# Decoder layer on 8 cores: the next head's projections one step later in the attention stage, and a later wait for the second output bank

### Which function is being tuned?

```python
q, k = rms_norm(q, q_norm_g), rms_norm(k, k_norm_g)       # per head, over its 128 channels
gate = q . mean_block(k)                                  # past blocks of 256 keys
sel  = top3(gate)                                         # causal own block + top 3 past blocks
p    = softmax(q . k * 128 ** -0.5 over own and selected blocks)
y    = p @ v
```

### What does the change do?

All projections of the next head but the last, and all the sum products but the last, move by one chunk. The wait for the second output bank is made just before the first product that writes it, instead of ahead of the first PV product of the block.

```diff
 SEQ = [(ti, g) for ti in range(2) for g in range(4)]
-QK1_AT = {n: k for k, n in enumerate((2, 6, 10, 14, 20, 26, 31, 36))}
-QK2_AT = {n: k for k, n in enumerate((4, 8, 12, 16, 22, 28, 33, 38))}
+QK1_AT = {n: k for k, n in enumerate((3, 7, 11, 15, 21, 27, 32, 36))}
+QK2_AT = {n: k for k, n in enumerate((5, 9, 13, 17, 23, 29, 34, 38))}
...
                 if kt == 0:
                     uo = [PS.take("O", "o", b, h, j, i) for i in range(2)]
                     e.wait_ge(*uo[0].empty)
-                    e.wait_ge(*uo[1].empty)
...
                 for qi in range(max(0, d), 4):
+                    if kt == 0 and qi == 2:
+                        e.wait_ge(*uo[1].empty)
                     i = e.mm_part(uo[qi // 2].t[:, (qi % 2) * 132:(qi % 2) * 132 + 129], p[:, qi * 128:(qi + 1) * 128],
                                   vtok[:, kt, h, 0:129], kt == 0 and qi % 2 == 0)
```

### Where does the old version spend its time?

One profiled execution on the slowest core, in us unless ns is written; L12 is line 12 of the kernel. 1 busy time (PEld: TensorE's weight loads), 2 busy tenths in 40 slices (PEclk: granted clock), 3 DMA queues, 4 the chain that ended last, 5 costly groups with the idle time before them and its releaser, 6 DMA issues.

```text
span 3373.4 us, 54469 instructions; the slowest of 8 cores (3336.0 to 3373.4 us)
## 1 busy us (share of the span) xinstructions
PE 2703.6 (80%) x14856; PEld 1338.1 (40%) x14856; DVE 1630.3 (48%) x2662; ACT 1809.3 (54%) x3114; POOL 1333.6 (40%) x2447
## 2 busy tenths in 40 slices
PE   2467777888888798898776767698887897999999
PEld 2233333444444343343432333344444453444443
DVE  0376662323322275664745777423333225584754
ACT  3465552577664463553626666447676545373543
POOL 3456652011127633344534566501111574232332
PEclk9799888999989899998887998899998997888888
DMA  7434333011125274574623222201110616473552
GB/s 151 67 45 60 56 47 58 17 33 44 30 44 117 54 121 90 99 149 92 139 50 61 38 37 36 48 7 35 39 35 17 132 51 103 79 131 80 103 105 53
DMA packets 95062, 232.13 MB, mean 69 GB/s; under 512 B 10032, under 2 KB 30672, under 8 KB 94256
## 3 DMA queue, kind: packets, MB, share of 16 engines
q0 software_dynamic: 68832, 158.42, 29.4%
q1 hardware_dynamic: 25936, 70.23, 6.7%
HBM read 369.83 MB, written 17.19 MB: 115 GB/s over the span
## 4 chain that ended last, share of the span: by engine, by line
PE 32%; DVE 18%; ACT 18%; issue 16%; POOL 11%; DMA 3%; ACTq 1%; DVEq 1%; POOLq 1%; SPq 0%
PE ps L114 27%; DVE ag L139 6%; ACT PT L124 4%; ACT ag L124 4%; DVE acc L139 3%; PE ps L117 2%; POOL x L127 2%; POOL tb L127 2%; PE ps L121 2%; ACT rawf L124 2%; DVE yv L127 2%; ACT lnv L124 2%; DVE av L139 2%; DMA wa<-w_ada 1%; POOL xn L136 1%
## 5 line engine op out<-in xcount | busy, mean ns | idle before, releaser
L114 PE MATMUL ps<-hT,wup 128*128 128x512 bf16 x2816 | 690.5, 412 | 46.5 <-DMA wup<-w_up 25.5
L114 PEld LDWEIGHTS ps<-hT,wup 128*128 128x128 bf16 x2816 | 291.8, 104 | 442.8 <-issue 278.7
L124 ACT ACTIVATE PT<-ps 128x512 bf16<-128x512 f32 (+3 forms) x640 | 338.7, 529 | 146.4 <-PE ps L114 75.6
L114 PE MATMUL ps<-wdn,actT 128*128 128x512 bf16 x1408 | 348.7, 415 | 32.1 <-DVE actT L127 32.1
L124 ACT ACTIVATE rawf<-ps 128x512 f32<-128x512 f32 x352 | 193.7, 587 | 300.6 <-POOL rawf L143 265.6
L139 DVE SCALAR_TENSOR_TENSOR ag<-rawf,pfm_sb,ag 128x512 f32<-128x512 f32 x352 | 266.1, 756 | 160.1 <-ACT ag L124 141.4
L158 POOL TENSOR_SCALAR_AFFINE_SELECT PT<-PT 128x128 bf16<-128x128 bf16 x256 | 74.7, 292 | 643.9 <-ACT PT L124 643.9
L117 PE MATMUL ps<-vtok,PT 128*128 128x129 bf16 x2176 | 232.1, 225 | 75.0 <-DVE y L135 54.3
L114 PE MATMUL ps<-hT,wx 128*128 128x512 bf16 x768 | 209.3, 422 | 88.9 <-ACT raw L124 66.7
L139 DVE SCALAR_TENSOR_TENSOR av<-rawf,pfm_sb,av 128x512 f32<-128x512 f32 x352 | 264.0, 750 | 18.6 <-DVE av L139 0.5
L143 POOL COPY fhalo<-rawf 128x2 f32<-128x2 f32 x352 | 109.2, 314 | 407.8 <-ACT rawf L124 407.8
(11 more groups left out here) (182 smaller groups left out, 4859.3 us busy)
## 6 DMA issues: line engine op xcount, KB each, us to landing
wup<-w_up POOLq DMA_DIRECT2D x176, 512.0 KB, 5.6
wx<-w_xbc POOLq DMA_DIRECT2D x96, 256.0 KB, 4.0
xt<-x SPq DMA_DIRECT2D x32, 512.0 KB, 4.9
wof<-w_out SPq DMA_DIRECT2D x64, 256.0 KB, 2.6
x<-x SPq DMA_DIRECT2D x32, 512.0 KB, 3.7
y<-x SPq DMA_DIRECT2D x32, 512.0 KB, 2.7
wdn<-w_down POOLq DMA_DIRECT2D x4, 2816.0 KB, 40.7
wa<-w_ada POOLq DMA_DIRECT2D x16, 512.0 KB, 6.2
```

What stands on the lines that cost most here:

```text
L114: return NO_INST if self.h is None else self.h.matmul(out, lhsT=lhsT, rhs=rhs, start=start, stop=stop)
L124: return NO_INST if self.h is None else self.h.activation(out=out, in_=in_, func=func, **kw)
```

### What were the times without the change?

| | before |
|---|---|
| time, median of 3 runs | 3421.71 us (3369.25 to 3497.02) |
| the profiled execution | 3374.98 us |
| its span, slowest core | 3373.4 us |
| PE busy in the span | 2703.6 us (80%) |
| DVE busy | 1630.3 us (48%) |
| ACT busy | 1809.3 us (54%) |
| POOL busy | 1333.6 us (40%) |
| 600 to 975 us (attention, first sequence): PE, ACT, DVE busy | 302.65, 256.98, 129.00 us |

### What was predicted before the run?

The prediction took TensorE to bound the attention stage: 64 us of waits removed less 20 us coming back gives 44 us, from 3373 us to about 3330 us. It predicted 3332 us, range 3300 to 3385 us.

### What happened to the run time?

Change in run time: +0.54%.

The changed kernel takes 1.0054 times the time of the kernel before, with a 95% interval of 1.0037 to 1.0071: about 18 us slower (3368.49 us median of 16 runs, 3364.02 us the fastest; before 3349.72 us the fastest). The two medians (3368.49 and 3367.61 us) lie closer than the ratio says, because several of the runs of before had one die at a lower granted clock; the ratio leaves such runs out.

A forecast was written before the change was run, and what follows sets the result against it.

The forecast's parts named there:

- 64 us: At 54 of 62 block changes in attention, projection products put into the wait for VectorE's write-out could save 64 us.
- 36.9 us a sequence: TensorE's waits at block changes per batch: 27.1 us put down to VectorE's write-out plus 9.8 us to GpSimd's mask.
- 20 us off: Around projections, ScalarE's exponentials, square and logarithm make TensorE's waits grow; a third of the gain, 20 us, comes back.
- The extra 1 us at the end of each head: Last projections, at steps 32 and 36, stand four steps apart instead of five: 1 us more for each of 14 heads.
- 44 us: Net gain forecast for the whole kernel: 64 us of waits removed less 20 us that come back.
- The late wait for the second bank: At a block's first PV products: worth about 0.1 us a block, only where no projection stands in the wait.
- The strongest way to the other side: ScalarE sets the pace, all 64 us return as waits for squares and scores, tighter last projections add 1 us per head: about 3387 us.

### Why was the prediction wrong?

Here a head's 40 key tiles fall into four query blocks, 0 to 3. The PV products of a block gather in two PSUM banks, and the first PV product of the next block waits until VectorE has written those banks out.

**The cause of the measured outcome.** The change made the kernel 0.54% slower (ratio 1.0054, 1.0037 to 1.0071) because at the start of query blocks 1 and 2 the write-out of the second output bank stood in VectorE's list behind the write of qT or kT of the next head, and that write moved back by one chunk together with the projection that was to cover the wait. The wait at block 1 grew from 1.28 to 1.90 us, the one at block 2 from 0.78 to 1.32 us, and the longer pause at block 1 was mostly followed by a stretch at half of TensorE's clock: the attention of both sequences went from 760.6 to 777.2 us. With VectorE's write-out put ahead of that write in the changed kernel, and nothing else altered, these waits vanished, the attention took 734.2 us, and the kernel went to 0.993 times before (0.9898 to 0.9961).

**The step that failed.** The prediction put the 1.89 us of projection into the wait and reckoned 64 us as free, on the reasoning that the wait is the write-out itself and that 54 of the 62 block changes have a projection to cover it. It took "VectorE is released, and then writes out" for granted. The waits at these 54 changes fell only from 58.1 us (core 3) to between 51.4 and 52.0 us (cores 2 to 7 of the changed kernel). Of the four kinds of block change two behaved as forecast: at the head's start the wait of 1.26 us went to zero, and at block 3 0.92 us became 0.42 us. At blocks 1 and 2 VectorE had the write of the projection before in front, and this hangs on a chain: sum product, logarithm, exponential, write of qT, write-out, PV product. The rows for this were at hand before the change. At the start of block 1 the kernel before has the sum product, on TensorE, and then on VectorE the write of qT, which waits for ScalarE, with the first step of the write-out right behind it:

```profile
717.87 0.38 PE L114 MATMUL ps<-sq,ones_b 128*128 128x512 bf16 x1
720.38 0.75 DVE L139 SCALAR_TENSOR_TENSOR qT<-ps,pfm_sb,rs 128x512 bf16<-128x512 f32 x1 [0.51 <-ACT rs L124]
721.05 0.16 DVE L149 RECIPROCAL rden<-ps 128x2 f32<-128x2 f32 x1
```

The sum product moved by a chunk with the projection, so the work between the two stayed nearly the same. Measured from the start of the sum product to the PV product that waits, the chain took 4.33 us before (717.87 to 722.20) and 4.81 us after (718.51 to 723.32). The difference of 0.48 us lies between the sum product and the logarithm (0.95 us before, 717.87 to 718.82; 1.42 us after, 718.51 to 719.93): there ScalarE had one exponential of scores to do, and now has the end of one and a whole second one, of 0.60 us.

**The size of the term.** The 64 us themselves were somewhat too many: the 54 waits came to 58.1 us. Of the 36.9 us a sequence that were spread over all changes, 2.3 us were waits for the mask, and 5.7 us belong to the last head, which has no projection in it and waits 2.93 us at its start.

**The clock was not in the sum.** The prediction counted waits, and a wait that grows by 0.6 us would have cost 0.6 us. In the first sequence of the changed kernel TensorE's time beside its busy time fell from 73.4 to 68.6 us, and the stage still grew by 9.9 us, as the busy time grew by 14.7 us. The granted clock in the stretch after the long wait, windows of PE in the changed kernel (length, busy time, clock, DMA share, GB/s):

```profile
717.40:723.30 5.90, 3.89 (x34) 1.00 0.17 44
723.50:727.40 3.90, 3.90 (x27) 0.58 0.02 4
727.40:735.00 7.60, 6.36 (x40) 0.99 0.12 35
```

Full rate (2.4 GHz) up to the end of the wait of 2.03 us, near half (1.2 GHz) for the 3.9 us after it, full again. Filling 1.6 us of that wait with products that nothing uses, while the bank came free no earlier, took the slow stretch away, and the two stages fell from 777.2 to 761.7 us and the kernel to 0.9988 times before (0.9955 to 1.0021). So the lower clock follows the pause and accounts for most of the 16.6 us; the other change, the waits themselves, nets to little: two kinds shorter, two kinds longer. The Trainium skill, "TensorE: Matmul & The Clock Gate", section "What's actually happening", says that a monitor sets this clock by how busy the engine has lately been; the trace agrees, with 0.58 after the pause and full rate where the pause was filled.

The fall did not come every time. Over its eight cores the changed kernel has 112 such pauses at block 1 (heads 0 to 6 of both sequences). After 93 of them the clock fell to about half; after 15, of 1.84 to 1.90 us, it stayed at full rate; the other 4 lie in a stretch at 0.81 on cores 0 and 1. From the first PV product of block 1 to that of block 2 it is 12.3 to 12.6 us with the fall and 11.2 to 11.3 us without, so one fall costs about 1 us, some 12 us of a core's two stages. A further 4 us of what the filling gave back came at the heads' starts: from a head's first score product to its first PV products, summed over the same 14 heads, it is 69.1 us in the changed kernel and 64.8 us in the filled one (core 5 of each), as the half rate that stands there in every version lasted less long. In the kernel before, none of the 112 pauses at this place, of 1.22 to 1.56 us, is followed by a fall. What besides the length of the pause decides is left open.

**ScalarE.** The prediction took 20 us off because ScalarE would fall behind once TensorE's pauses were gone. In the changed kernel the pauses were not gone, and TensorE waited less for the square (11.1 us against 14.4 in the first sequence). With most of the pauses really gone, in the kernel with the write-out first, this wait was 18.6 and 19.8 us in the two sequences, where it had been 14.4 and 14.2 us: 9.8 us more in all. The worry pointed the right way, at half of its size. The extra 1 us at the end of each head, feared for the last two projections, did not show: the waits for kT at the heads' starts were 23.4 us before and 23.3 us after in the first sequence. That kernel gained about 26 us in the attention against before, not 44 us, though the waits at blocks 0, 1 and 2 were covered and the one at block 3 halved: PE's busy time in it is still 10.8 us above before (625.43 against 614.68), at a clock of 0.93.

**The late wait for the second bank** was put at 0.1 us a block where no projection stands in it. Alone it left the clock at 0.94 and 0.95 and made the two stages 3.8 us shorter (756.8 against 760.6), on average over the cores 6.7 us; the move of the steps without it was 1.0059 times before (1.0044 to 1.0075). That term had the right sign; it could not turn the result. It also helped where a projection stands in the wait, as at blocks 1 and 2 the projection did not cover it: 2.01 and 1.43 us without the late wait, 1.90 and 1.32 us with it.

**The range** of 3300 to 3385 us holds the median of 3368 us, but by luck: the direction, 1.3% faster, was wrong. The forecast counted from the one profiled execution of 3373 us, while the kernel before takes 3349.72 us at its fastest; 44 us less than that would have been about 3306 us. The strongest way to the other side named ScalarE as what would take the gain back; it was the order of VectorE's list, and the clock.

### What carries over to other kernels?

When work of one engine is moved into a wait, follow the releasing engine's list backwards from the instruction that releases: if something ahead of it hangs on the work that is moved, the wait moves along. Move the releasing instruction to the front of that list first; here the same change cost 0.5% with the old order of VectorE's list, gained 0.7% with the new one, and the new order alone gained nothing measurable. And look at the busy time and granted clock of the stage before and after, not only at the waits: waits of 1.3 us at one place left TensorE's clock alone, and waits of 1.9 us there were followed by half of it at 93 of 112 places.

### What did the runs show of the hardware?

- Pauses of 1.22 to 1.56 us at the start of block 1 left TensorE at full rate at all 112 places of the kernel before (clock 1.00 between 722.4 and 726.5 us, after one of 1.41 us); after a pause of 2.03 us at the same place in the program of the changed kernel the clock was 0.58 for 3.9 us. Pauses of 1.84 us and more were followed by such a fall at 93 places and not at 15. What TensorE ran right before the two pauses was nearly the same: eight projection products, and then one PV and one score product (before) or two PV products (after).
- Extra products can cost less than nothing: 26 products of 128 columns in the pause (1.61 us) made the two attention stages 10.2 and 5.3 us shorter than in the changed kernel.
- Before and after, the eight products of the projection that follows a head's first chunks take 2.5 to 3.6 us on the cores shown, instead of 1.89 us: the wait for kT at the start of a head (2.6 to 3.2 us) is likewise followed by half the clock (0.56 between 712 and 716 us in the kernel before). No run tried to fill that wait.

The two stretches of the kernel before (core 3), after the wait for kT and after the pause of 1.41 us; the second line counts TensorE alone:

```profile
712.00:716.00 4.00, 3.76 (x12) 1.36 (x9) 1.89 (x6) 1.13 (x3) 0.87 (x3) 0.56 0.64 124
722.40:726.50 4.10, 4.06 (x34) 1.00 0.02 4
```
